# VectorE's order of work ahead of the first Strassen pair of a feed-forward layer

**Profile.** How to read it: one execution, slowest core, us unless ns; L and a number is a source line. 1 busy time by engine, 2 the same in 40 slices (tenths; PEclk the granted TensorE clock), 3 DMA queues, 4 the chain that set the end, 5 groups by cost and what they waited for, 6 DMA issues and landing times. The chain is left out here.

```text
span 1212.0 us, 22180 instructions
## 1 busy us (share of the span) xinstructions
PE 1195.4 (99%) x8532; PEld 1054.8 (87%) x8532; DVE 686.7 (57%) x1204; ACT 644.2 (53%) x1098; POOL 675.0 (56%) x404
## 2 busy tenths in 40 slices
PE   9999999999999999999999999999999999999997
PEld 7877887999999988887777888888799999998885
DVE  4556628866666640027678855554986656572105
ACT  4167825767777751225544356453677676773211
POOL 4343353878787643535743347464387777754441
PEclk9999999999999999999999999999999999999999
DMA  7332041433333242232244243123242424224231
GB/s 246 111 139 71 2 167 47 135 103 107 104 106 105 78 151 87 104 104 69 88 122 123 72 138 97 27 71 104 74 125 83 130 81 130 79 96 148 71 104 69
DMA packets 148972, 123.30 MB, mean 102 GB/s; under 512 B 20866, under 2 KB 123460, under 8 KB 148868
## 3 DMA queue, kind: packets, MB, share of 16 engines
q1 hardware_dynamic: 141124, 118.57, 31.4%
q10 hardware_dynamic: 7744, 3.32, 1.1%
HBM read 117.93 MB, written 3.70 MB: 100 GB/s over the span
## 5 line engine op out<-in xcount | busy, mean ns | idle before, releaser
L859 POOL TENSOR_TENSOR w_lo<-w_raw,w_hi 128x1024 fp32r<-128x1024 f32 (+1 forms) x120 | 279.2, 2348 | 335.5 <-ACT w_hi L1037 311.0
L1037 ACT ACTIVATE w_hi<-w_raw 128x1024 fp32r<-128x1024 f32 (+1 forms) x120 | 117.1, 1022 | 189.6 <-issue 140.9
L942 POOL TENSOR_TENSOR w_lo<-w_raw,w_hi 128x512 fp32r<-128x512 f32 x120 | 157.2, 1332 | 48.3 <-ACT w_hi L1069 39.9
L2375 PE MATMUL bank<-x_hi,w_hi 128*128 128x256 f32 x640 | 181.5, 284 | 2.2 <-DVE x_lo L1640 1.2
L2377 PE MATMUL bank<-x_hi,w_lo 128*128 128x256 f32 x640 | 181.1, 283 | 0.0
L2376 PE MATMUL bank<-x_lo,w_hi 128*128 128x256 f32 x640 | 181.1, 283 | 0.0
L2151 PE MATMUL bank<-w_hi,x_hi 128*128 128x512 f32 (+1 forms) x380 | 148.0, 389 | 2.0 <-ACT g_v L1284 1.4
L1593 DVE SCALAR_TENSOR_TENSOR x_tm<-x_tm,bank 128x512 f32<-128x512 f32 x32 | 22.0, 688 | 223.2 <-PE bank L2153 215.7
L2152 PE MATMUL bank<-w_lo,x_hi 128*128 128x512 f32 (+1 forms) x380 | 144.7, 381 | 0.0
L942 POOL TENSOR_TENSOR w_lo<-w_sum,w_hi 128x512 fp32r<-128x512 f32 x80 | 113.1, 1425 | 46.1 <-ACT w_hi L1069 46.0
L2153 PE MATMUL bank<-w_hi,h_lo 128*128 128x512 f32 x352 | 136.9, 389 | 0.0
(11 more groups left out here) (357 smaller groups left out, 2663.2 us busy)
## 6 DMA issues: line engine op xcount, KB each, us to landing
w_raw<-ffn_w_gate_dram SPq DMA_DIRECT2D x80, 256.0 KB, 3.4
w_raw<-ffn_w_up_dram SPq DMA_DIRECT2D x80, 256.0 KB, 3.0
w_raw<-ffn_w_down_dram SPq DMA_DIRECT2D x20, 1024.0 KB, 5.0
w_raw<-od_w_in_dram SPq DMA_DIRECT2D x16, 1024.0 KB, 5.6
w_raw<-ev_w_in_dram SPq DMA_DIRECT2D x8, 1024.0 KB, 6.2
w_raw<-ev_w_out_dram SPq DMA_DIRECT2D x4, 1024.0 KB, 5.0
w_raw<-od_w_out_dram SPq DMA_DIRECT2D x4, 1024.0 KB, 5.0
x_fm<-x_fm_dram SPq DMA_DIRECT2D x8, 256.0 KB, 6.4
```

The lines of the kernel that those rows point to most:

```text
L859: pool.tensor_tensor(w_lo[:, w_slot(b), c], w_raw[:, b % 2, c], w_hi[:, w_slot(b), c].bitcast(F32), ALU.subtract).then_inc(w_lo_ready, 1)
L942: pool.tensor_tensor(lo, operand_in(layer, o), hi.bitcast(F32), ALU.subtract).then_inc(s["op_lo_pool"], 1)
L1037: act.activation(w_hi[:, w_slot(i), c], w_raw[:, i % 2, c], ACT.Copy).then_inc(w_hi_ready, 1)
L2375: pe.matmul(ps, w[0], x[0], start=start, stop=False, skip_group_check=True)
```

**Old kernel.**

| what | value |
|---|---|
| time, median of 3 runs (lowest to highest) | 1214.39 us (1213.37 to 1214.42) |
| time of the profiled execution | 1214.19 us |
| its span | 1212.0 us |
| PE, TensorE's products, busy | 1195.4 us, 99% of the span |
| DVE, VectorE, busy | 686.7 us, 57% |
| ACT, ScalarE, busy | 644.2 us, 53% |
| POOL, GpSimd, busy | 675.0 us, 56% |
| granted TensorE clock, mean | 0.998 |

**Task.**

```python
D_MODEL, SEQ, DEPTH = 1024, 512, 2
D_FF = ((8 * D_MODEL + 3 * 256 - 1) // (3 * 256)) * 256

def _swiglu(x, w_gate, w_up, w_down):
    return (jax.nn.silu(x @ w_gate) * (x @ w_up)) @ w_down

def reference(x, ...):
    for layer in range(DEPTH):
        ...
        x = _layer_norm(ALPHA * x + mix, ln1_g[layer], ln1_b[layer])
        x = _layer_norm(ALPHA * x + _swiglu(x, ffn_w_gate[layer], ffn_w_up[layer], ffn_w_down[layer]),
                        ln2_g[layer], ln2_b[layer])
    return x
```

**Modification.** In each of the two layers, VectorE multiplies the second plain feature tile (`first_pair(1)`), makes T1's low part (`sum_low("T1")`) and then operand 5's low part before it makes the four sums of the first up block, where it made those sums first. ScalarE makes T1's high part ahead of operand 5's.

```diff
@@ ScalarE, into_ffn
                 operand_to_high(layer, 4)
+                sum_to_high(0, "T1")
                 operand_to_high(layer, 5)
-                sum_to_high(0, "T1")
@@ VectorE, into_ffn
                 first_pair(0)
+                first_pair(1)
+                sum_low("T1")
+                operand_to_low(layer, 5)
                 weight_sums(b1 + 1, SUMS)
-                first_pair(1)
-                operand_to_low(layer, 5)
-                sum_low("T1")
                 operand_to_low(layer, 7)
```

**Predicted.** The prediction took TensorE, busy almost all the time, as the bound: waits of 3.1 and 0.2 us made 3.3 us a layer, 6.6 us over two layers. It forecast 1221.0 us, between 1218.8 and 1222.8 us.

**Outcome.** Change in run time: +0.76%.

The changed kernel takes 1223.13 us, median of 4 executions (1221.99 to 1224.32), beside 1214.09 us for the kernel before (4 executions): a ratio of 1.0076, 95% interval 1.0064 to 1.0089, so 9.0 us slower. The profiled execution took 1221.99 us, with a span of 1219.8 us against 1212.0; TensorE's busy time grew by 1.5 us only (1196.9 against 1195.4 us). The other 6.3 us of the longer span is time in which TensorE stands.

The account below looks back on a forecast made before the run.

Parts of the forecast that it names:

- the old wait of gate product 5 for T1's low part: At the first Strassen pair of each layer, TensorE's wait, 1.2 us over both layers, was to be taken away.
- the sums would start 4.1 us later: VectorE's up-block sums, behind 4.1 us of moved work, start near 226.9 us instead of 222.83, delaying ScalarE's operand 7.
- gate product 5 would begin 3.1 us later: On TensorE, it waits for ScalarE's copy of gate product 6 and begins near 232.9 us instead of 229.82.
- up product 6, the next one, another 0.2 us: On TensorE, it may wait 0.2 us for the equally late copy of up product 1, making 3.3 us a layer.
- the rest of the layer is bound by TensorE and gives nothing back: Behind these waits nothing is regained, so the loss stays 3.3 us a layer, counted twice as 6.6 us.
- The direction: Whole kernel: slower by over 0.2% at chance 0.89, within 0.2% at 0.08, faster by over 0.2% at 0.03.
- the upper bound of 1222.8 us: Upper end of the range given for the whole kernel's time, 1218.8 to 1222.8 us.

**Why the prediction was wrong.**

The main cause of the measured outcome: VectorE's four sums of weight quarters, which start 4.24 us later behind the work moved ahead of them, hold ScalarE at the high part of operand 7 (one of these sums). Everything behind that operand in ScalarE's list comes late, above all the copies out of PSUM that TensorE waits for. TensorE stood 3.11 us in each layer ahead of gate product 5, whose bank ScalarE had to copy out first, as the profile after shows. Two runs show the cause from both sides. With VectorE's order as it was before and ScalarE alone held by idle copies, the kernel took 1221.87 us beside 1213.70. With VectorE's order as changed and only ScalarE's list rearranged, gate product 5 began at 9.42 us after the first gate product instead of 12.69, and the loss fell from 10.0 us (1224.31 against 1214.31, the changed kernel timed again) to 5.05 us (1218.75 against 1213.70).

- The prediction said that the old wait of gate product 5 for T1's low part (T1 is a sum of activation quarters; 1.2 us over both layers) would go. It went.
- It said that the sums would start 4.1 us later, and with them operand 7. They start 4.24 us later, counted from the first gate product. The parts came out otherwise: T1's low part took 1.88 us instead of 2.31, operand 5's 1.77 us instead of 1.12. That these two misses nearly cancel was luck.
- It said that gate product 5 would begin 3.1 us later and up product 6, the next one, another 0.2 us. Measured: 3.14 us, and 0.15 us in the layer where the clock stayed up.
- The step that failed is "the rest of the layer is bound by TensorE and gives nothing back", from which it took 3.3 us a layer and 6.6 us in all. The rest of the layer lost more. In layer 0 of the profiled execution, where the clock stayed at full, the added time was 3.38 us at up product 2, 3.57 us at up product 3, 3.66 us at the second pair's start and 4.15 us behind its first up product, whose wait for VectorE grew from 0.49 to 0.99 us. ScalarE began the high part of the next operand that VectorE splits behind operand 7 (operand 12) 3.62 us late, and VectorE's low part of it took 1.22 us instead of 0.69; so VectorE's next sums, and with them that product, came 4.16 us late. With 24 idle matmuls in each layer keeping TensorE busy through the wait, and the clock at full, a layer lost 4.2 us, both layers together 8.4 us up to the second pair.
- The prediction has no term for TensorE's clock. During the stand of 3.11 us the granted clock fell to 0.50, that is 1.2 GHz, and stayed there for 3 to 7 us, in one layer of one profiled execution and in both layers of another. The fall of 3.4 us cost nothing up to the second pair, as TensorE then waited less there; the falls of nearly 7 us cost 0.7 and 0.9 us. Executions of the changed kernel with a mean clock of 0.993 took up to 1224.61 us. With TensorE kept busy through the wait, the kernel took 1222.16 us beside 1224.31; 1.6 us of the difference lies between the stands and the second pair.
- It passed over a wait of 0.56 us for GpSimd before the first up product of the first pair, whose low part took 2.26 us instead of 1.29 beside VectorE's moved work. TensorE would have waited for the copy anyway, so nothing came of it.
- The direction was right, and the time, 1223.13 us, lay over the upper bound of 1222.8 us. The larger loss behind product 5 alone would have stayed within the range, as the 1222.16 us with the clock at full show; the clock's falls carried the median past its end (the executions of the changed kernel with a mean clock of 0.996 and 0.994 took 1221.99 and 1222.49 us, those with 0.993 took 1223.77 and 1224.32 us).

ScalarE's standing idle in front of one operand, while later ones were ready, is a matter of order: in the run with ScalarE's list rearranged, operands 8 and 9 stood ahead of operand 7 and ran at 223.99 and 224.53 us, where the changed kernel had them at 230.16 and 230.70 us. The Trainium skill, page "TensorE: Matmul & The Clock Gate", section "Architectural detail: the array is 16× 32×32, not 1× 128×128", says that the queues of ScalarE and VectorE are "strict FIFO"; the trace agrees, with 5.28 us of idleness in front of operand 7.

How much of the loss a still better order of ScalarE's list could take back stays open. The best one tried kept 5.05 us, with 1.53 us a layer at the copy before up product 3. That operand 5's, T1's and operand 12's low parts changed in length because of GpSimd's work at the same time was read from the timeline, not tried.

**What to carry to other kernels.**

Moving a late operand forward on one engine pushes back what stood there; follow what was pushed back through the next engine's list, to the first entry behind it that the bottleneck waits for. Price the lateness to the end of the stage and not to the first wait: here 3.1 us at the first wait became 4.2 us a layer. ScalarE was 4.2 us late at its first copy behind the hold and still 3.6 us late at the next operand that VectorE needed, and VectorE took 0.5 us more over that one. Moving two copies ahead only moved the wait to the next copy, where TensorE stood 1.99 us. A stand of the matrix engine can cost a second time through its clock (here 0 to 0.9 us a layer), so add that to the range.

**What the runs showed of the hardware.**

The clock fell after a shorter stand, too. With two of ScalarE's copies moved ahead of operand 7, TensorE stood 1.99 us in the second layer and was at work again at 899.70 us; stretches of this execution show the fall after that (us; busy us and instructions of PE, PEld, DVE, ACT, POOL; granted TensorE clock; DMA share; GB/s):

```profile
899.00:900.00 1.00, 0.30 (x2) 0.31 (x3) 1.00 (x2) 0.84 (x3) 1.00 (x2) 1.00 0.00 0
900.00:901.00 1.00, 1.00 (x10) 1.00 (x9) 0.87 (x3) 0.84 (x3) 1.00 (x2) 0.87 0.08 16
901.00:902.00 1.00, 1.00 (x6) 1.00 (x6) 0.97 (x3) 0.54 (x1) 1.00 (x2) 0.50 0.60 173
```

TensorE had been busy for about a microsecond when the clock fell. In layer 0 of the same execution, with the same 1.99 us, it didn't fall; nor did it in layer 0 of the first profile of the changed kernel, with the same 3.11 us as in layer 1. So the length of the stand alone doesn't settle whether the clock falls. With 24 idle matmuls keeping TensorE busy through the wait, the granted clock stayed at 2.4 GHz (1.00) behind the same late copy. The Trainium skill, page "TensorE: Matmul & The Clock Gate", section "What's actually happening", says that "the default state is throttled, and activity releases the throttle"; the traces agree in that the clock fell at such stands (0.50 in the rows above) and that filling the stand kept it up (mean 0.998 to 0.999).

VectorE's low part of T1, one operation of 128 x 1024 elements, took 2.31 us in the kernel before, 1.88 us in the changed one and 1.21 us with ScalarE held alone, where GpSimd had finished its operand at 226.98 us and had nothing to do until 230.96 us:

```profile
227.45 1.21 DVE L1644 TENSOR_TENSOR x_lo<-x_sum,x_hi 128x1024 fp32r<-128x1024 f32 x1
```

GpSimd's low part of the first up operand took 2.26 us beside VectorE's T1 in the changed kernel and 1.29 us before. The Trainium skill, page "Trainium Architecture — The Big Picture", section "What this means for kernel authors", says that VectorE and GpSimd share a port pair of the SBUF and lock each other out of it; the trace agrees in that each took longer beside the other (GpSimd 2.26 against 1.29 us, VectorE's T1 1.88 against 1.21 us), and no run here tells a lock from a shared bandwidth.
